# Two products per arriving tile behind a norm, and p's product placed beside the update of x

**Profiler page.** One profiled execution on the slowest core, in us unless ns is written; L12 is line 12 of the kernel. 1 busy time (PEld: TensorE's weight loads), 2 busy tenths in 40 slices (PEclk: granted clock), 3 DMA queues, 4 the chain that ended last, 5 costly groups with the idle time before them and its releaser, 6 DMA issues.

```text
span 3496.1 us, 36730 instructions
## 1 busy us (share of the span) xinstructions
PE 3104.5 (89%) x14486; PEld 2560.4 (73%) x14486; DVE 1776.2 (51%) x1804; ACT 1185.8 (34%) x1880; POOL 1090.6 (31%) x426
## 2 busy tenths in 40 slices
PE   5888789999999999999697898899966679999997
PEld 4666568887878888888586777688855567777786
DVE  5788843112253444444666434677734746656533
ACT  2666720001131000000232223576732425555511
POOL 2111024444434444444255332112122122121152
PEclk9999999999989999999798998999997899999998
DMA  2000021112111111111012121100031110000131
GB/s 94 19 25 31 19 90 49 49 49 80 59 31 49 49 49 49 49 49 49 31 61 102 37 73 52 73 31 25 31 126 49 43 36 25 31 25 31 55 115 67
DMA packets 44572, 178.99 MB, mean 51 GB/s; under 512 B 4672, under 2 KB 5696, under 8 KB 43392
## 3 DMA queue, kind: packets, MB, share of 16 engines
q1 hardware_dynamic: 32976, 119.89, 10.8%
q10 hardware_dynamic: 11440, 56.89, 4.1%
HBM read 147.40 MB, written 29.36 MB: 51 GB/s over the span
## 4 chain that ended last, share of the span: by engine, by line
PE 74%; DVE 12%; issue 6%; ACT 6%; POOL 1%; DMA 0%; ACTq 0%; DVEq 0%; SPq 0%; POOLq 0%
PE ps L456 50%; PE ps L994 4%; PE aux L905 3%; PE ps L844 2%; PE ob L482 2%; PE ps L889 2%; PE ps L556 1%; PE ob L924 1%; PE ob L927 1%; PE ob L925 1%; PE aux L907 1%; DVE zb L1754 1%; PE aux L585 1%; DVE acc L1659 1%; DVE hl L1634 1%
## 5 line engine op out<-in xcount | busy, mean ns | idle before, releaser
L413 POOL TENSOR_TENSOR wh<-raw,con 128x1024 fp32r<-128x1024 f32 x211 | 511.1, 2422 | 2344.3 <-PE ps L456 1511.4
L415 POOL TENSOR_TENSOR wl<-raw,wh 128x1024 fp32r<-128x1024 f32 x211 | 579.4, 2746 | 16.6
L456 PE MATMUL ps<-hh,wh 128*128 128x512 f32 x1696 | 535.4, 397 | 34.3 <-DVE hl L1634 21.1
L456 PE MATMUL ps<-hl,wh 128*128 128x512 f32 x1696 | 530.3, 394 | 0.0
L456 PE MATMUL ps<-hh,wl 128*128 128x512 f32 x1696 | 529.5, 394 | 0.0
L456 PEld LDWEIGHTS ps<-hh,wh 128*128 128x128 f32 x1696 | 320.5, 191 | 107.6 <-issue 29.3
L456 PEld LDWEIGHTS ps<-hl,wh 128*128 128x128 f32 x1696 | 323.9, 191 | 68.7
L456 PEld LDWEIGHTS ps<-hh,wl 128*128 128x128 f32 x1696 | 323.2, 191 | 68.5
L1634 DVE TENSOR_TENSOR px_l<-px,px_h 128x512 fp32r<-128x512 f32 (+3 forms) x288 | 214.0, 745 | 115.5 <-ACT px_h L1491 113.4
L1876 DVE TENSOR_TENSOR y_t<-y_t,ps 128x1024 f32<-128x1024 f32 x120 | 146.5, 1221 | 174.5 <-PE ps L456 174.5
L1231 ACT ACTIVATE ff<-fr 128x1024 f32<-128x1024 f32 x32 | 34.0, 1061 | 563.7 <-DVE fr L1865 563.7
(11 more groups left out here) (339 smaller groups left out, 6032.6 us busy)
## 6 DMA issues: line engine op xcount, KB each, us to landing
raw<-wall SPq DMA_DIRECT2D x211, 512.0 KB, 3.5
spill_x<-x_t ACTq DMA_DIRECT2D x2, 4096.0 KB, 12.1
spill_out<-ot ACTq DMA_DIRECT2D x16, 512.0 KB, 2.6
go<-spill_out ACTq DMA_DIRECT2D x16, 512.0 KB, 4.8
xold_t<-spill_x ACTq DMA_DIRECT2D x2, 4096.0 KB, 16.2
x_t<-xt SPq DMA_DIRECT2D x8, 512.0 KB, 8.0
spill_o<-op ACTq DMA_DIRECT2D x4, 1024.0 KB, 3.8
o_all<-spill_o ACTq DMA_DIRECT2D x2, 2048.0 KB, 10.2
```

What stands on the lines that cost most here:

```text
L413: pool.tensor_tensor(wh[:, s, :, :], raw[:, s, :, :], ones.unsqueeze(1).broadcast_to([P, KT, P]), ALU.mult).then_inc(w_high, 1)
L415: pool.tensor_tensor(wl[:, s, :, :], raw[:, s, :, :], wh[:, s, :, :].bitcast(F32), ALU.subtract).then_inc(w_split, 1)
L456: m = pe.matmul(ps[:, w, a:b], lw[:, sl, k, :], r[:, i, a:b], start=(i == 0 and j == 0), stop=(i == len(ks) - 1 and j == 2))
```

**Starting point.**

| what | value |
|---|---|
| time, median of 3 | 3501.67 us (3499.49 to 3505.22) |
| profiled execution: its own time | 3497.93 us |
| profiled execution: span | 3496.1 us |
| PE busy | 3104.5 us (89%) |
| PE weight loads busy | 2560.4 us (73%) |
| DVE busy | 1776.2 us (51%) |
| ACT busy | 1185.8 us (34%) |
| POOL busy | 1090.6 us (31%) |
| mean granted clock of PE | 0.95 |
| chain that ended last, by engine | PE 74%, DVE 12%, issue 6%, ACT 6%, POOL 1% |
| PE waiting for DVE's `acc` before sums of squares | 72.7 us in 5 waits |
| PE waiting in products for `y_l`, for `hl`, for `wl` | 27.9, 21.1 and 12.8 us |

**Computes.**

```python
def first_block(x, ...):
    h = rms_norm(x, g_pre_mix);  proj = h @ w_in          # q, k, v, ... of stick-breaking attention
    ...
    x = x + rms_norm(mixed, g_post_mix)
    h = rms_norm(x, g_pre_mlp)
    f = jnp.square(jax.nn.relu(h @ w_up)) @ w_down        # feed-forward, D_FF = 4096
    x = x + rms_norm(f, g_post_mlp)                       # the update of x by the feed-forward
    ple_gate = jax.nn.sigmoid(rms_norm(x, g_ple) @ w_ple_gate)
    return x + ple_gate * (p @ w_ple_proj)                # p: 1024 x 256, p's product

def second_block(x, mem, ...):
    mem_n = rms_norm(mem, mem_norm); h = x
    for i in range(2):
        hn = rms_norm(h, norm_pre[i])
        k_m, v_m = ... (mem_n @ w_mem_kv[i])
        ... = split(hn @ w_in_i)      # first used: q_m, the queries of memory attention
        y = concat([main, memory_attention(q_m, k_m, v_m)]) * silu(gate)
        h = h + rms_norm(y @ w_out[i], norm_post[i])
    return h
```

**Change tried.** A new function `two_products` waits for both slabs, and then, for each tile, runs the six matmuls of the first product and the six of the second. It replaces the first two products at seven places: q and k after the first norm, the first two up products, the first two gate products, the two q_m products of either layer, and the first two output products of layer 0. Since it signals `slab_begun` for its second slab only at the last tile, an earlier instruction (a transpose of `norm_row` or of `mv`, or a small added matmul in `output`) gives the signal for its first slab. p's product moves to the update of x by the feed-forward: its first output tile ahead of the sums of squares of the feed-forward, the second ahead of that norm's `row`, six behind it; the load and the splitting of p move into the last step of the feed-forward, and the evacuation of p's output tiles goes between ACT's squares of the updated x.

```diff
--- before.py
+++ after.py
@@ -178,7 +178,7 @@
     fr, ff = at(24, "fr", [P, S], F32), at(25, "ff", [P, S], F32)
 
     p_t = at(16, "p_t", [P, 2, S], F32)
-    p_h, p_l = at(18, "p_h", [P, 2, S], F32R), at(20, "p_l", [P, 2, S], F32R)
+    p_h, p_l = at(20, "p_h", [P, 2, S], F32R), at(16, "p_l", [P, 2, S], F32R)
     pg = at(22, "pg", [P, S], F32)
 
     m_t = at(16, "m_t", [P, KT, N_MEM], F32)
@@ -466,11 +466,29 @@
             proj(slot, sl, ks, rh, rl, n, ready)
             return w
 
-        def transposes(src, n):
+        def two_products(rh, rl, ready, begun=True):
+
+            slabs, slots = [slab(), slab()], [work()[1], work()[1]]
+            t.fresh = False
+            for k in range(KT):
+                ready(k)
+                for i in range(2):
+                    for j, (lw, r) in enumerate(((wh, rh), (wh, rl), (wl, rh))):
+                        for a in (0, HALF):
+                            m = pe.matmul(ps[:, slots[i], a:a + HALF], lw[:, slabs[i], k, :], r[:, k, a:a + HALF],
+                                          start=(k == 0 and j == 0), stop=(k == KT - 1 and j == 2))
+                            if j == a == 0 and k == (0, KT - 1)[i] and (i == 1 or not begun):
+                                m.then_inc(slab_begun, 1)
+                    if k == KT - 1:
+                        m.then_inc(work_done, 1)
+
+        def transposes(src, n, slab_next=False):
 
             w, slot = work()
             for j in range(n):
                 m = pe.transpose(ps[:, slot, j * P:(j + 1) * P], src[:, j * P:(j + 1) * P], ident)
+                if j == 0 and slab_next:
+                    m.then_inc(slab_begun, 1)
             m.then_inc(work_done, 1)
             return w
 
@@ -502,16 +520,18 @@
                 pe.wait_ge(sq_ready, i + 1)
                 column_sums(sq[i % 2], n, bank).then_inc(sq_used, 1)
 
-        def norm_row(n):
+        def norm_row(n, slab_next=False):
 
             pe.wait_ge(rs_ready, t.next(rs_ready))
             for j in range(n // P):
                 m = pe.transpose(row[:, j * P:(j + 1) * P], rs[:, j:j + 1].broadcast_to([P, P]), ident)
+                if j == 0 and slab_next:
+                    m.then_inc(slab_begun, 1)
             m.then_inc(row_done, 1)
 
-        def norm_stats(ktiles, n):
+        def norm_stats(ktiles, n, slab_next=False):
             tile_sums(ktiles, n)
-            norm_row(n)
+            norm_row(n, slab_next)
 
         def with_sums(make):
 
@@ -534,7 +554,7 @@
                 evacuated(t.now("work") - 1)
                 transposes(vts[pair % 2], 8)
             else:
-                product(range(KT), hh, hl, ready=ready if piece == "q" else None)
+                product(range(KT), hh, hl)
 
         def sb_part(step):
 
@@ -610,7 +630,8 @@
                                   start=False, stop=True, skip_group_check=True)
             m.then_inc(av_done, 1)
 
-        for piece in ("q", "k", "v", "vt"):
+        two_products(hh, hl, ready, begun=False)
+        for piece in ("v", "vt"):
             sb_project(piece, 0)
         for w in (t.now("work") - 2, t.now("work") - 1):
             evacuated(w)
@@ -658,7 +679,7 @@
 
         ready = from_split(KT)
         with_sums(lambda m: product(range(KT), hh, hl, ready=ready if m == 0 else None))
-        norm_row(S)
+        norm_row(S, slab_next=True)
 
 
         split_ready = norm_tiles(KT)
@@ -670,12 +691,12 @@
 
         nch = FF // FF_CHUNK
         for c in range(nch + 1):
-            if c < nch:
+            if c == 0:
+                two_products(hh, hl, ready)
+                norm_row(S)
+            elif c < nch:
                 for j in range(2):
-                    product(range(KT), hh, hl, ready=ready)
-                    ready = None
-                if c == 0:
-                    norm_row(S)
+                    product(range(KT), hh, hl)
             if c > 0:
                 b = t.take(tile_split, 2)
                 for q in range(2):
@@ -683,19 +704,21 @@
                     for m in range(4):
                         product([2 * m, 2 * m + 1], f_h[(c - 1) % 2], f_l[(c - 1) % 2], sl=sl,
                                 ready=(lambda i: pe.wait_ge(tile_split, b + i + 1)) if q == m == 0 else None)
-        norm_stats(KT, S)
-        norm_stats(KT, S)
+        ready = from_split(2)
+        for m in range(KT):
+            if m % 4 == 0:
+                sl = slab()
+            product([2 * (m % 4), 2 * (m % 4) + 1], p_h, p_l, sl=sl, ready=ready)
+            ready = None
+            if m == 0:
+                tile_sums(KT, S)
+            elif m == 1:
+                norm_row(S)
+        norm_stats(KT, S, slab_next=True)
         nready = norm_tiles(KT)
-
-        ready = from_split(2)
-        for q in range(2):
-            sl = slab()
-            for m in range(4):
-                product([2 * m, 2 * m + 1], p_h, p_l, sl=sl, ready=ready)
-                ready = None
-        for m in range(KT):
-            product(range(KT), hh, hl, ready=nready)
-            nready = None
+        two_products(hh, hl, nready)
+        for _ in range(KT - 2):
+            product(range(KT), hh, hl)
         pe.wait_ge(macc_ready, 1)
         clear_sums(0)
         column_sums(m_acc, N_MEM, 0).then_inc(mstat_done, 1)
@@ -715,7 +738,7 @@
             for j in range(2):
                 w = product(range(KT), m_h, m_l, n=N_MEM)
                 evacuated(w)
-                transposes(mv, 2)
+                transposes(mv, 2, slab_next=(layer == j == 1))
 
         ready = norm_tiles(KT)
 
@@ -801,8 +824,7 @@
 
         def memory_attention(layer, ready):
 
-            product(range(KT), hh, hl, ready=ready)
-            product(range(KT), hh, hl)
+            two_products(hh, hl, ready)
             attend(4, MEMORY[layer], lambda piece, group: product(range(KT), hh, hl),
                    lambda h: [q[:, h % 2, :] for q in pads[h // 2]], lambda h: (km_h[layer][:, h // 2, :], km_l[layer][:, h // 2, :]),
                    lambda h, kb: (vm_h[layer][:, kb, h * 64:h * 64 + 64], vm_l[layer][:, kb, h * 64:h * 64 + 64]),
@@ -812,9 +834,15 @@
             for m in range(KT):
                 product(range(KT), hh, hl)
 
-        def output():
+        def output(two):
             ready = from_split(KT)
-            with_sums(lambda m: product(range(KT), y_h, y_l, ready=ready if m == 0 else None))
+            if two:
+                pe.matmul(aux[:, 0, 0:8], zero_r[:, :].bitcast(F32), ones[:, 0:8], start=True, stop=True,
+                          skip_group_check=True).then_inc(slab_begun, 1)
+                two_products(y_h, y_l, ready)
+            for m in range(2 if two else 0, KT):
+                product(range(KT), y_h, y_l, ready=ready if m == 0 else None)
+            tile_sums(KT, S)
             norm_row(S)
 
 
@@ -964,10 +992,10 @@
                     latent_vt(h + 1)
             if step >= AV_LAG:
                 values(step - AV_LAG)
-        output()
-
-
-        norm_stats(KT, S)
+        output(True)
+
+
+        norm_stats(KT, S, slab_next=True)
         ready = norm_tiles(KT)
         memory_attention(1, ready)
         product(range(KT), hh, hl)
@@ -1028,7 +1056,7 @@
             if step >= AV_LAG:
                 values(step - AV_LAG)
         gates()
-        output()
+        output(False)
         assert t.now("slab") == TOTAL_SLABS, (t.now("slab"), TOTAL_SLABS)
 
     vcol = lambda c, rows=slice(0, P): vec[rows, c:c + 1]
@@ -1236,19 +1264,26 @@
             elif 1 < c < nch:
                 skip(KT)
             elif c == nch:
+                act.wait_ge(work_done, t.now("work"))
+                act.dma_start(p_t[:, :, :], pt.rearrange("(k p) s -> p k s", p=P)).then_inc(p_in, 16)
                 for m in range(KT):
 
                     w = t.take("work")
                     evacuated(w)
                     square(y_t[:, m, :])
-        act.dma_start(p_t[:, :, :], pt.rearrange("(k p) s -> p k s", p=P)).then_inc(p_in, 16)
+                    if m == 2:
+                        act.wait_ge(p_in, 16)
+                        for k in range(2):
+                            copy(p_h[:, k, :], p_t[:, k, :]).then_inc(high_ready, 1)
         roots(S, D)
-        act.wait_ge(p_in, 16)
-        for k in range(2):
-            copy(p_h[:, k, :], p_t[:, k, :]).then_inc(high_ready, 1)
-        norm_stats(x_t, KT, S, D, updated())
-
-        norm_tiles(KT, S, hh, lambda k: take_out(y_t[:, k, :]))
+        updated_tile = updated()
+        for k in range(KT):
+            updated_tile(k)
+            square(x_t[:, k, :])
+            take_out(y_t[:, k, :])
+        roots(S, D)
+
+        norm_tiles(KT, S, hh)
 
 
         act.dma_start(m_t[:, :, :], memt.rearrange("(k p) s -> p k s", p=P)).then_inc(m_in, 16)
@@ -1876,17 +1911,18 @@
                     dve.tensor_tensor(y_t[:, m, :], y_t[:, m, :], ps[:, slot, :], ALU.add).then_inc(work_free[slot], 1)
                     if c == nch and m > 1:
                         squares(m - 1)
```

(9 more changed lines are left out.)

**After the run.** New time over old: 0.9981, so close to no change.

| | before | changed |
|---|---|---|
| median of 10 runs | 3499.01 us (3490.05 to 3505.72) | 3492.78 us (3490.61 to 3498.08) |
| profiled execution: its own time | 3497.93 us | 3497.59 us |
| profiled execution: span | 3496.1 us | 3495.8 us |
| PE busy | 3104.5 us | 3112.3 us |
| PE waiting for `acc`, for `y_l` | 72.7, 27.9 us | 49.9, 17.2 us |

The ratio of the times is 0.9981, 95% interval 0.9973 to 0.9990: 6 us less of 3500. The two profiled executions lie only 0.3 us apart, the changed kernel's being near the upper end of its ten.

What follows compares the result with a forecast made beforehand. It took PE to be bound, where the change acts, by what feeds it. Terms -11 - 1 - 3.5 - 2 + 6 gave -11.5 us, so 3490 us, 3478 to 3502 in 8 of 10 cases.

Steps and rivals of the forecast that it cites:

- p's product beside the update: Feed-forward's update of x and gate's pair: most of p's 96 matmuls fit beside it, column sums speed up; 11 us net gain.
- priced in the forecast: Behind every pair: third product's slab split only at the last tile, 5.7 us, 4.3 open; low-clock restart about 2 us more.
- q_m pair of layer 0: Layer 0's first two q_m products: tiles were ready, now it waits for its second slab as well; +6 us.
- q/k and up pairs: First products after the norms: sharing tiles saves 5 to 7 us, about offset by the pair's price; 0 to -1 us.
- Output pair of layer 0: First two output products of layer 0: slower tiles make sharing pay more; -3.5 us.
- q_m pair of layer 1: First two q_m products of layer 1: running them as a pair gains; -2 us.
- The rival that the prediction named: Update delayed 5 us, clock low, four exposed slab waits cost 6 us each against 5 saved: about 3508 us; slower 0.12.

**Why the prediction was right in its range and wrong in its largest term.**

The prediction said 3490 us, 3478 to 3502, that is 11.5 us less than before, and gave 0.62 to a gain of over 0.2%. Measured: 3492.78 us against 3499.01 us, ratio 0.9981 (0.9973 to 0.9990). The direction and the range held; the size was about half of what was forecast, and 0.19% is just under the bound that the prediction thought likeliest to be passed. That the range held is partly luck: p's product fell short by 9.7 us, and two pairs gained 5.0 us more than forecast, most of it by a side effect that the prediction did not have.

**The main cause of the small gain.** Two losses eat most of what the change saves. The first explains most of the distance to the forecast: p's product beside the update saved 9.2 us behind the update (124.4 us before, 115.3 after, from the column sums behind the update to the sums behind the gate), but it delayed and stretched the update itself by 7.9 us. The second was priced in the forecast and is what keeps the pairs small: a pair of products holds both weight slabs until its last tile. The split of the next slab then starts only 1.0 to 1.1 us before the pair ends, and PE waited 3.79, 4.72 and 3.79 us for `wl` behind the pairs of q/k, gate and output. Where the tiles were there already, in the q_m pair of layer 0, it waited 4.90 us for its second slab.

Three runs show this. With the second product of each pair three tiles behind the first, which frees the first slab 24 matmuls before the end instead of 6, the kernel took 3486.26 us instead of 3492.78, and its stages sum to 12.2 us less. With the pair of layer 0's q_m products taken back, that stage fell from 125.3 to 118.3 us and the kernel took 3488.83 us. With the norm's row put ahead of p's second tile, and the split that ran beside the update moved behind it, the stage of p and the gate fell from 183.8 to 176.8 us and the kernel took 3489.73 us. Only the first of the three is clear of the changed kernel by the time alone (ratios to the kernel before, timed beside each: 0.9940 to 0.9971 against 0.9973 to 0.9990); the other two rest on their stages.

**Term by term.**

- *p's product beside the update, with the gate's pair: forecast -11 us.* Measured -1.3 us, which is within what one stage moves by, and with p's move alone the kernel took 3498.79 us (ratio 0.9994, 0.9984 to 1.0004): no gain. This step failed, in three parts of its sum. First, the prediction put nothing for the update's start; it started 4.7 us later. DVE's split of p (2.35 us) and an `acc` stretched beside a split of POOL (2.48 instead of 1.21 us) put the sums ahead of the update off by 3.5 us, p's second tile stood in front of the norm's row for 3.0 us, and only 1.9 us came back, since p's first tile let those sums take 5.13 instead of 7.00 us. Second, it put nothing for the update's length; it was 28.8 us instead of 25.6, since the begin of p's second slab let POOL split the next one beside DVE, whose operations took 2.24 and 3.43 us instead of 1.22. Third, it had the column sums behind the update at 3.5 us for the fuller PE; they took 6.95 us at a granted clock of 0.51, after 3.5 us without work. With the row first and that split moved behind the update, the stage fell by 7.0 us: 3.1 from the start, 3.2 from the length, 2.3 from the sums, and about 1 back for a later first tile, which adds up within 0.5 us.
- *q/k and up pairs: forecast 0 to -1 us.* Measured +1.2 and -0.4. The mechanism was right (4.3 us open behind the pair, a restart at the low clock): q/k's pair ends 4.2 us sooner relative to its first tile, then PE waits 3.8 us, and the v product behind it takes 12.8 instead of 11.2 us.
- *Output pair of layer 0: forecast -3.5 us, measured -6.0.* The mechanism was right, but the sum left a term out. The signal for the pair's first slab comes from an earlier instruction, so POOL's split, which ran beside DVE's tiles before the change (1.89 and 3.40 us instead of 1.22 for two of its operations), now ends before the first of them. The last tile is made 26.1 instead of 28.4 us after the first, and these 2.3 us are not the pair's doing. The product behind the pair started at the upper clock here (0.73 us for its first two matmuls); that does not explain the gain, since with the row ahead of p's second tile the same place restarted at the lower one (1.22 us) and the stage took 100.4 us, against 100.2.
- *q_m pair of layer 1: forecast -2 us, measured -4.5.* The same term was left out: before the change two of DVE's `hl` took 3.28 and 2.09 us beside POOL's split, in the changed kernel only the first took 2.07. The last tile is made 22.4 instead of 24.5 us after the row's transposes begin, 2.1 us sooner. No run moved a signal alone at these two places, so this division is read from the two traces and not shown by an experiment.
- *q_m pair of layer 0: forecast +6 us, measured +7.9.* The mechanism was right, with the restart at the low clock and the later evacuation on top of the slab's split. The stage without the pair took 117.4 us before the change and 118.3 and 118.5 us in two other kernels, so the cost is about 7 us.

Against the stages' -3.1 us the forecast's -11.5 us was thus too much by 9.7 us on p, by 1.8 on the q/k and up pairs and by 1.9 on the q_m pair of layer 0, and too little by 5.0 us on the two pairs that paid. The rival that the prediction named (the update delayed by 5 us, the clock low, the slab waits at nearly their full price, 3508 us) described the losses on p well; the output pair and the q_m pair of layer 1 paid for them.

The Trainium skill, SBUF — State Buffer, section Who interferes with whom, states that a DVE instruction with two inputs in SBUF contends with a GpSimd instruction that reads SBUF, and that whichever comes first blocks the other. This case agrees: beside POOL's split the two-input `x_t` and `acc` operations took 2.24 and 3.43 us instead of 1.22, while POOL, which came to its `wh` with an `x_t` of DVE under way (1.22 us) and an `acc` right behind it, had 3.97 us for what takes 2.39.

What stays open: each stage is read from one execution, and the same p and gate code took 185.0 and 183.6 us in two traces, so single stages carry an error of over 1 us. The stages' -3.1 us, the 0.3 us of the two executions and the 6.2 us of the medians differ, and part of that can be seen. In the changed kernel's profiled execution 2.5 of the 4.5 us of layer 1's q_m pair were lost again behind it: from that norm's row to the last norm's row of the program it took 765.3 us, 767.3 before, and 762.4 to 763.2 in three other kernels with a pair there. From 162 to 172 us behind that row its granted clock was 0.83, where those three had 1.00. A fourth, with the row ahead of p's second tile, had 0.83 as well and took 766.3 us. Why the clock fell in some executions and not in others is not shown.

**What to carry to other kernels.**

Interleaving two products over tiles that arrive slowly trades the wait for tiles against a wait for weights, since with two buffers both are held to the end: see in the trace how long the refill takes, and release the first buffer early, by letting the second product lag some tiles. Pair only where the tiles really come one by one; where they are all there, the pair must wait for its second slab (7 us here). Work moved into an idle stretch of PE can bring its feeders along (the split of the next slab, the split of p), and they run on, or beside, the engine that bounds that stretch: put signals that start such work behind the stretch, or well before it, as at layer 0's output here, and what the critical engine waits for ahead of the filling.

**What the runs showed of the hardware.**

Keeping TensorE busy did not reliably keep its clock through a short gap. In the update's window the granted clock was 0.82 with PE busy 15.29 of 19 us, and after 3.5 us without work it was 0.51 in the sums; with p's move alone the gap was 1.73 us and the 32 column sums still took 6.91 us. With the row first, after a gap of 1.68 us, the first 16 column sums took 1.95 us, at the upper level, and the clock fell within the next 16. The length of the gap did not decide it alone: ahead of the update, with the code of before, two traces had the same gap of 2.53 us, and the first 16 sums took 3.57 us in one and 1.95 in the other.

The Trainium skill, TensorE: Matmul & The Clock Gate, Part 1, states that the number of slow matmuls at a start varies between runs of the same kernel. The traces agree as far as they go: the 32 column sums of these two traces, of the same code, took 7.00 and 4.96 us.
